# Two gathers before the loads: a wait in the opening of an expert stage

### Which function is being tuned?

```python
def hier_moe(h, w_rg, b_rg, w_re, b_re, w_eg, w_eu, w_ed):
    t = h.reshape(B * L, D)
    ...                                  # the router picks two experts of a token
    hid = jax.nn.silu(jnp.einsum("td,edf->tef", t, w_eg)) * jnp.einsum("td,edf->tef", t, w_eu)
    y = jnp.einsum("tef,efd->td", hid * gate[..., None].astype(hid.dtype), w_ed)
```

### Which lines change?

SP's prologue loads units 0 and 1 of the first expert, then waits for each of the two gather semaphores to show the first gather of this opening, then loads units 2 and 3. All later loads follow in SP's order, as before. `hold(sp)` is an increment of a semaphore that nothing waits on.

```diff
                     def prologue():
-                        for q in range(4):
+                        for q in range(2):
+                            load(0, q, 0, q)
+                        for i in range(2):
+                            sp.wait_ge(r_xg[i], ((done + r) * (NE // 2) + 1) * 16)
+                            hold(sp)
+                        for q in range(2, 4):
                             load(0, q, 0, q)
```

### What does the profiler show before the change?

One profiled execution on the slowest core, in us unless ns is written; L12 is line 12 of the kernel. 1 busy time (PEld: TensorE's weight loads), 2 busy tenths in 40 slices (PEclk: granted clock), 3 DMA queues, 4 the chain that ended last, 5 costly groups with the idle time before them and its releaser, 6 DMA issues.

```text
span 1956.0 us, 31552 instructions
## 1 busy us (share of the span) xinstructions
PE 1770.5 (91%) x11747; PEld 1559.7 (80%) x11747; DVE 1094.1 (56%) x1622; ACT 713.1 (36%) x1061; POOL 628.9 (32%) x414
## 2 busy tenths in 40 slices
PE   3999999999999997899689999999999999859990
PEld 1899999888898974677579999998889898647770
DVE  1257785546222236799753777655432332669985
ACT  1333331445100003588643333134430000238872
POOL 2243443322344450111205433332324445111102
PEclk8999999999999998899889999999999999969995
DMA  7428882212355576999753222231225556189974
GB/s 283 103 66 279 286 307 67 74 56 71 105 169 178 164 253 224 351 402 401 293 160 85 60 60 61 62 80 53 63 83 175 165 172 239 57 292 391 402 297 182
DMA packets 260657, 355.65 MB, mean 182 GB/s; under 512 B 45568, under 2 KB 178064, under 8 KB 259504
## 3 DMA queue, kind: packets, MB, share of 16 engines
q1 hardware_dynamic: 231568, 273.58, 42.6%
q10 hardware_dynamic: 21472, 53.04, 7.4%
q0 software_dynamic: 7488, 27.27, 3.7%
HBM read 319.95 MB, written 67.44 MB: 198 GB/s over the span
## 4 chain that ended last, share of the span: by engine, by line
PE 74%; DVE 9%; issue 5%; DMA 4%; ACT 4%; DVEq 2%; POOL 1%; ACTq 1%; POOLq 0%; SPq 0%; PEldq 0%
PE ps L1965 45%; PE ps L2449 6%; PE ps L2045 3%; PE ps L1980 3%; PE ps L2467 2%; DMA raw<-in_w_ada 2%; DVE w_lo L1861 2%; PE ps L1996 2%; PE ps L2230 2%; PE ps L2260 2%; PE ps L2243 2%; DVE xT_lo L1866 1%; PE ps L2031 1%; PE ps L2134 1%; DVE x L1691 1%
## 5 line engine op out<-in xcount | busy, mean ns | idle before, releaser
L838 POOL CAST w_hi<-raw 128x1024 fp32r<-128x1024 f32 (+1 forms) x173 | 169.5, 980 | 809.5 <-PE ps L1965 528.3
L1965 PE MATMUL ps<-hT_hi,w_hi 128*128 128x320 f32 x1728 | 399.8, 312 | 5.2 <-POOL w_lo L840 3.2
L1965 PE MATMUL ps<-hT_hi,w_lo 128*128 128x320 f32 x1728 | 393.3, 308 | 0.0
L1965 PE MATMUL ps<-hT_lo,w_hi 128*128 128x320 f32 x1728 | 393.2, 308 | 0.0
L840 POOL TENSOR_TENSOR w_lo<-raw,w_hi 128x1024 fp32r<-128x1024 f32 (+1 forms) x173 | 373.1, 2157 | 25.0 <-issue 0.2
L1965 PEld LDWEIGHTS ps<-hT_hi,w_hi 128*128 128x128 f32 x1728 | 286.4, 188 | 13.5 <-issue 3.8
L1965 PEld LDWEIGHTS ps<-hT_lo,w_hi 128*128 128x128 f32 x1728 | 288.8, 188 | 0.0
L1965 PEld LDWEIGHTS ps<-hT_hi,w_lo 128*128 128x128 f32 x1728 | 288.7, 188 | 0.0
L871 POOL DMA_INDIRECT xg<-h_scratch,sidx x32 | 50.8, 1588 | 352.0 <-PE ps L2440 216.0
L1185 ACT ACTIVATE sg<-ps 128x640 f32<-128x640 f32 x32 | 22.5, 704 | 337.8 <-PE ps L1965 322.0
L1598 DVE SCALAR_TENSOR_TENSOR s_sb<-ps,con 128x384 f32<-128x384 f32 (+2 forms) x80 | 40.8, 552 | 111.3 <-PE ps L2230 111.3
(11 more groups left out here) (341 smaller groups left out, 3287.1 us busy)
## 6 DMA issues: line engine op xcount, KB each, us to landing
raw<-in_w_in SPq DMA_DIRECT2D x104, 512.0 KB, 4.6
raw<-in_w_ada SPq DMA_DIRECT2D x90, 512.0 KB, 6.8
expert_scratch<-in_zeros SPq DMA_DIRECT2D x16, 2048.0 KB, 11.5
raw<-in_w_exp_down SPq DMA_DIRECT2D x36, 512.0 KB, 11.6
raw_more<-in_w_exp_gate SPq DMA_DIRECT2D x68, 256.0 KB, 8.2
raw_more<-in_w_exp_up SPq DMA_DIRECT2D x68, 256.0 KB, 10.7
expert_scratch<-yo ACTq DMA_DIRECT2D x32, 512.0 KB, 6.5
raw<-in_w_exp_gate SPq DMA_DIRECT2D x60, 256.0 KB, 8.6
```

The lines of the kernel that those rows point to most:

```text
L838: nc.gpsimd.tensor_copy(hi[:, 0:n], raw[:, slot, 0:n])
L1965: ins = mm(ps[0:m, 2 * b + c, 0:HT], w[:, k * m:(k + 1) * m], act_pair[h][:, chunk0 + k, HT * c:HT * (c + 1)], start=(k == 0 and i == 0), ...
```

### How fast was the old version?

| | us |
|---|---|
| median of 3 runs | 1956.82 |
| lowest and highest run | 1952.89, 1960.05 |
| span of the profiled execution, first to last instruction | 1956.0 |
| PE busy | 1770.5 (91%) |
| DVE busy | 1094.1 (56%) |
| ACT busy | 713.1 (36%) |
| POOL busy | 628.9 (32%) |

### Faster or slower?

Run time stayed within half a per cent, up by 0.39%.

The changed kernel takes 1963.12 us (median of 9 runs, 1959.76 to 1965.76), the kernel before, run beside it, 1955.53 us. The ratio is 1.0039 with a 95% interval of 1.0028 to 1.0050: slower by 7.6 us, 5.5 to 9.8 us.

A forecast was written before the change was run, and what follows sets the result against it. The prediction took a latency chain from indices and gather to DVE's low part to bound the openings; at 13.6 us each they lose about 3.5 and 2.5 us, together 6 us, giving 1963 us, between 1956.5 and 1969 us.

The forecast's parts named there:

- The bound: Both openings: a latency chain ending in DVE's low part releases the first gate-up matmul; a later start lasts to the end.
- The gathers leave the path: Both openings: without the crowd of weight loads the gathers leave the path, one taking 4.9 us; units 2 and 3 join.
- The sum: Second gather's issue to first gate-up matmul: 13.6 us, before 10.1 and 11.1 us; openings lose about 3.5 and 2.5 us.
- Later units: Loads behind the first four units: they come late too, but PE needs them some 10 us later, so nothing added.
- The way to no slowdown: Openings: gather lands in 4 us, unit in 3 us, leaving about 1 us, some 1958 us; same within 0.3%: chance 0.40.

### Why was the prediction right?

The prediction forecast 1963 us, a loss of 6 us; the kernel took 1963.12 us, a loss of 7.6 us. The mechanism was right. That the two times agree to 0.1 us is luck: the loss was put 1.6 us too low, and the kernel before, from which it was counted, was taken at 1956.8 us where its nine runs have a median of 1955.5 us.

The main cause of the 7.6 us: units 2 and 3 of the first expert are loaded only after both gathers have landed, and ACT and DVE, bound to their order, take them first: ACT rounds both, and DVE lowers the first of them, before they touch the first rows. The first gate-up matmul starts 3.9 and 4.0 us later after the second gather's issue (14.0 instead of 10.1 us in the first layer, 15.1 instead of 11.1 us in the second). With all four units loaded ahead of the same wait, and nothing else altered, the kernel took 1953.4 us instead of 1963.1 us (the kernel before had 1955.7 us and 1955.5 us beside them). That isolates the cause.

**The bound.** The prediction said that a chain of latencies bounds the opening, ending in DVE's low part of the first rows, and that a later start lasts to the end. The openings' losses sum to 8.0 us, the measured slowdown is 7.6 us. In the one pair of traces not all of it can be followed: from the first gather to the last, the first stage is longer by 1.6 us only and the second by 3.5 us. In the first stage the kernel before ran part of its second gate-up at 1.2 GHz, the lower of TensorE's two levels (granted clock 0.66 on average between 805 and 810 us, 7.15 us for 24 matmuls), the changed kernel all of it at 2.4 GHz (granted 1.00, 5.80 us). Its first gate-up was shorter too, 7.45 us against 8.32 us; the two make 2.2 us of the 2.3 us that are missing there. This differs from trace to trace and isn't tied to the change by them: the second gate-up of the first stage took 5.8 to 8.5 us in five traces, one of each kernel. So that the whole loss lasts to the end rests on the medians, of nine runs each, and not on these traces.

**The gathers leave the path.** The prediction said that without the crowd of loads the gathers no longer set the start. Right: they landed in 4.7 us instead of 7.3 us (median of the two) in the first opening, and PE's wait for them went from 2.0 us and 2.8 us to nothing. Its price for one, 4.9 us, was called that of a gather with little traffic beside it, but the two gathers that it was read from have others issued behind them every 1.2 us; that it came so near to the 5.0 us of the second gather is partly luck. The Trainium skill ("DMA: Bandwidth & Descriptors", section "Anatomy of one DMA — SWDGE (gpsimd) path") puts a fixed 2.0 us and the bytes at 436 GB/s on a DMA that GpSimd issues, which for 512 KB is 3.2 us by estimate. The first opening's two gathers took 4.4 and 5.0 us, longer than that, but each had the other beside it on the queues, so the opening doesn't show what one alone would take.

**The sum.** The prediction added up the way from the second gather's issue to the first gate-up matmul. Term by term, as it was said and as both openings of the changed kernel show it, in us:

| from the second gather's issue | said | first | second |
|---|---|---|---|
| gather lands, SP issues unit 2 | 5.1 | 5.12 | 5.72 |
| unit 2 lands, ACT begins on it | 3.95 | 3.42 | 3.33 |
| ACT rounds units 2 and 3 | 2.1 | 3.07 | 3.69 |
| from the rows' rounding to the matmul | 2.41 | 2.40 | 2.39 |
| sum | 13.6 | 14.0 | 15.1 |

The term that was too small is the third: it took unit 3 to have landed when ACT was done with unit 2. ACT waited 1.07 and 1.69 us for it. Units 4 and on followed into the queues at once, which may be why, but no run isolates it. The second term was too large by 0.5 and 0.6 us. The second opening was put at a loss of 2.5 us and had 4.0 us, 0.6 us of that in the first term, from a gather that took 5.6 us.

**Later units.** The prediction added nothing for the units behind the fourth, which are loaded late too, and rightly here: behind the openings ACT waits for no load in the changed kernel. PE starts late as well there, and where it does not, the same loads come too late. With the wait kept and the first rows moved ahead of units 2 and 3, the first gate-up started 2.3 and 3.1 us earlier than before the change, but ACT then waited 8.6 us in all for loads in the second stage, its last four steps took 41.7 us instead of 40.0 us, and the kernel took 1956.6 us, no less than the 1955.7 us of the kernel before. The longer steps are 1.7 us of what was lost again; the rest stays open.

**The way to no slowdown.** The prediction's rival was that the gather lands in 4 us and the unit in 3 us. It was half there: the unit took 3.4 and 3.3 us, but the gather 5.0 and 5.6 us, and the wait for unit 3 outweighed the gain. Its price was added up wrongly, too: by the prediction's own terms it leaves 1.6 and 0.6 us, some 2.2 us in all, not about 1 us.

### What carries over to other kernels?

Before a load is held back to make room for another transfer, look at who takes it next and what stands behind it in that engine's order: a late operand delays all that follows it, even work that doesn't need it. Hold back only what the engines reach later; here, with the wait behind the fourth unit instead of the second, the second gather took 5.3 and 6.4 us (7.6 and 8.8 us with no wait, 5.0 and 5.6 us with the wait behind the second unit), and the loss was gone. A gain over no wait at all was not clear of the noise. And where a stage runs with full queues, a lead in loads is a stock: a later start of the loads together with an earlier start of the arithmetic can use it up many steps on.

### What did the runs show of the hardware?

In the first opening a gather of 512 KB took 4.7 us (median of two, each beside the other) once the first two units had landed, and 7.3 us with the loads of twelve units and more issued around it: 2.6 us of its time was the company of the loads on the queues. In the steady part of an expert stage the queues are full (402 GB/s, DMA share 1.04 between 840 and 880 us) while PE sets the pace at 10.0 us for an expert; once the weights' lead was gone, the same step took 10.3 to 10.6 us. An estimate says the same: six units, one gather and one store of 512 KB each are 4.19 MB for an expert, and at 402 GB/s that is 10.4 us. So the queues are the slower side by 0.4 us for each expert, and the lead hides it until it is used up.
